# Overflow tiles of two 64-row halves on column groups, their turn moved forward, and fillers ahead of the key and value turn

## The edit

An overflow tile of 128 rows is now two halves of 64 rows, and the halves may be of two experts; `cx` counts halves, and `extra_tab` holds an expert for each of 14 halves, and behind them the number of tiles. The gate/up and down products of such a tile run as four column groups of 32 rows, two groups a half, each with its half's weights, which stand in two ring slots. The first overflow tile's gather waits for one main turn less, and its turn and copy stand in the loop at expert 15, ahead of expert 14's down product. A later tile's weights wait for all four products of the tile before it. In layer 0's end four fillers (128x512 products with no use) run after the fourth of five residual tiles is collected, ahead of the key and value turn.

```diff
-EXTRA = 2 * NTOK // 128
+HALVES = 2 * -(-(NTOK - 128) // 64)
+EXTRA = HALVES // 2
...
-        EXTRA_SLOTS = (2, 0)
+        def extra_slots(l, x):
+            return (2, 3) if l == 0 else (0, 1)
...
+            pe.wait_ge(sem("collected@0"), at("collected@0", NT - 1))
+            keep_clock(pe, 4)
             turn_pe(pe, "kv", xhat, NT, turn=TURN_KV, turned=first_heads)
...
+            def extra_turn(x):
+                pe.wait_ge(sem(f"x{l}_rows"), at(f"x{l}_rows", 16 * (x + 1)))
+                for k in range(KD):
+                    mm = pe.transpose(ps[k // 4][:, 128 * (k % 4):128 * (k % 4) + 128], xg[:, 0, 128 * k:128 * k + 128], ident)
+                mm.then_inc(sem(f"x{l}_pe"), 1)
+            def extra_gate_up(x):
+                for h in range(2):
+                    pe.wait_ge(sem(f"x{l}_w{h}"), at(f"x{l}_w{h}", 48 * (x + 1)))
+                pe.wait_ge(sem(f"x{l}_dve"), at(f"x{l}_dve", 3 * x + 1))
+                if x == 0:
+                    pe.wait_ge(sem(f"hidden@{l}"), at(f"hidden@{l}", NE - 1))
+                for k in range(KD):
+                    for g in range(4):
+                        gu = RG(extra_slots(l, x)[g // 2] * SLOT, 4096).rearrange("p (k n) -> p k n", k=KD)
+                        mm = pe.matmul(ps[2][32 * g:32 * g + 32, :], xgT[:, k, 32 * g:32 * g + 32], gu[:, k, :], start=(k == 0), stop=(k == KD - 1), tile_position=(0, 32 * g))
+                mm.then_inc(sem(f"x{l}_pe"), 1)
...
                 if e < NE - 1:
                     turn(e + 1, (e + 1) % 2, (e + 1) // 2)
+                else:
+                    pe.wait_ge(sem(f"extra_tab@{l}"), at(f"extra_tab@{l}", 1))
+                    n_extra = pe.value_load(extra_tab[0:1, HALVES:HALVES + 1], min_val=0, max_val=EXTRA)
+                    with pe.If(n_extra > 0):
+                        extra_turn(0)
                 down(e - 1, (e - 1) % 4)
             hidden_turn(NE - 1, 1)
             down(NE - 1, 3)
...
             for x in range(EXTRA):
                 with pe.If(n_extra > x):
...
+                    if x > 0:
+                        extra_turn(x)
+                    extra_gate_up(x)
...
                     for c in range(2):
                         for f in range(2):
-                            mm = pe.matmul(ps[5 + c][:, :], hT[:, f, :], dn[:, f, 512 * c:512 * c + 512], start=(f == 0), stop=(f == 1))
+                            for g in range(4):
+                                dn = RG(extra_slots(l, x)[g // 2] * SLOT + 4096, 2048).rearrange("p (f n) -> p f n", f=2)
+                                mm = pe.matmul(ps[5 + c][32 * g:32 * g + 32, :], hT[:, f, 32 * g:32 * g + 32], dn[:, f, 512 * c:512 * c + 512],
+                                               start=(f == 0), stop=(f == 1), tile_position=(0, 32 * g))
...
# VectorE, tile_counts (token_slots: one comparison each for 128 to 768 of a place in place of 128 to 512 of a rank)
-                for q in range(2, 5):
-                    link(v, v.scalar_tensor_tensor(b_, r["cnt"], 128.0 * q, a_, ALU.is_gt, ALU.add))
+                for q in range(1, HALVES // 2):
+                    link(v, v.scalar_tensor_tensor(b_, r["cnt"], 128.0 + 64 * q, a_, ALU.is_gt, ALU.add))
...
# VectorE, expert loop
                 if e < NE - 1:
                     xgT_out(e + 1)
+                else:
+                    n_extra = v.value_load(extra_tab[0:1, HALVES:HALVES + 1], min_val=0, max_val=EXTRA)
+                    with v.If(n_extra > 0):
+                        extra_xgT(0)
                 y_half(e - 1, (e - 1) % 2)
...
# SyncE, weights of the overflow tiles
-                        if x < 2:
-                            sp.wait_ge(sem(f"down@{l}"), at(f"down@{l}", NE - 3 + EXTRA_SLOTS[l] + x))
-                        else:
-                            if 4 * (x - 1) > 0:
-                                sp.wait_ge(sem(f"x{l}_pe"), at(f"x{l}_pe", 4 * (x - 1)))
-                        e = sp.value_load(extra_tab[0:1, x:x + 1], min_val=0, max_val=NE - 1)
-                        for dst, src in wload(l, e, EXTRA_SLOTS[l] + x % 2):
-                            sp.dma_start(dst, src).then_inc(sem(f"x{l}_w{x % 2}"), 16)
+                        for h, slot in enumerate(extra_slots(l, x)):
+                            if x == 0:
+                                sp.wait_ge(sem(f"down@{l}"), at(f"down@{l}", NE - 3 + slot))
+                            else:
+                                sp.wait_ge(sem(f"x{l}_pe"), at(f"x{l}_pe", 4 * x))
+                            e = sp.value_load(extra_tab[0:1, 2 * x + h:2 * x + h + 1], min_val=0, max_val=NE - 1)
+                            for dst, src in wload(l, e, slot):
+                                sp.dma_start(dst, src).then_inc(sem(f"x{l}_w{h}"), 16)
...
# GpSimd, gather of the first overflow tile
-                pool.wait_ge(sem(f"turned@{l}"), at(f"turned@{l}", NE))
+                pool.wait_ge(sem(f"turned@{l}"), at(f"turned@{l}", NE - 1))
```

More of the change, by code:

```diff
@@ L67 @@
 for _n, _w in (("ident", 128), ("before", 128), ("ones", 128), ("mean", 128), ("rev4", 4), ("expert", 16),
-               ("upto", 256), ("tile", 8), ("comb", 64), ("isc0", 1), ("isc1", 1), ("headmask", 8), ("newbias", 4 * NDEC), ("stack", 20), ("low4", 16)):
+               ("upto", 256), ("tile", HALVES), ("comb", 64), ("isc0", 1), ("isc1", 1), ("headmask", 8), ("newbias", 4 * NDEC), ("stack", 20), ("low4", 16)):
     CCOL[_n] = (_at, _w)
@@ L85, in constants @@
     t["upto"] = np.tile((e[None, :] <= e[:, None]).reshape(1, -1), (128, 1))
-    t["tile"] = np.tile(np.arange(EXTRA), (128, 1))
+    t["tile"] = np.tile(np.arange(HALVES), (128, 1))
     row_s, row_c, row_ht = p // 64, p // 16 % 2, 16 * (p // 32 % 2) + p % 16
@@ L192, in program @@
         junk = sb("junk", [128, D])
-        small = sb("small", [128, 1920])
+        small = sb("small", [128, 1800])
         ids = sb("ids", [128, NT], I32)
@@ L196, in program @@
         extra_tok = sb("extra_tok", [128, EXTRA], I32)
-        extra_tab = sb("extra_tab", [128, EXTRA + 1], I32)
+        extra_tab = sb("extra_tab", [128, HALVES + 1], I32)
         chosen = sb("chosen", [128, NT, NE], BF16)
@@ L324, in program @@
             e12=5, rs=5, rsg=5, v2=5, idf=5, gate1=5, gate2=5, OH=160, rc=10, slot=80, s1=5,
-            s2=5, cnt=16, nx=16, nx2=16, cx=16, px=16, xbase=16, cmp=128, xe=9, rank=80, ext=80, diff=80).items()}
+            s2=5, cnt=16, nx=16, nx2=16, cx=16, px=16, xbase=16, xe=HALVES + 1, rank=80, ext=80, diff=80).items()}
         r["t1"] = r["etmp"]
@@ L1302, in moe_pe @@
             down(NE - 1, 3)
-            pe.wait_ge(sem(f"extra_tab@{l}"), at(f"extra_tab@{l}", 1))
-            n_extra = pe.value_load(extra_tab[0:1, EXTRA:EXTRA + 1], min_val=0, max_val=EXTRA)
             for x in range(EXTRA):
                 with pe.If(n_extra > x):
[L1309 to L1323, removed]
+                    if x > 0:
+                        extra_turn(x)
+                    extra_gate_up(x)
                     pe.wait_ge(sem(f"x{l}_dve"), at(f"x{l}_dve", 3 * x + 2))
@@ L1326, in moe_pe @@
                         mm = pe.transpose(ps[4][:, 128 * f:128 * f + 128], hm[:, 0, 128 * f:128 * f + 128], ident)
-                    mm.then_inc(done, 1)
+                    mm.then_inc(sem(f"x{l}_pe"), 1)
                     pe.wait_ge(sem(f"x{l}_act"), at(f"x{l}_act", 3 * x + 2))
@@ L1332, in moe_pe @@
                     else:
-                        if 3 * x > 0:
-                            pe.wait_ge(sem(f"x{l}_dve"), at(f"x{l}_dve", 3 * x))
+                        pe.wait_ge(sem(f"x{l}_dve"), at(f"x{l}_dve", 3 * x))
                     for c in range(2):
                         for f in range(2):
-                            mm = pe.matmul(ps[5 + c][:, :], hT[:, f, :], dn[:, f, 512 * c:512 * c + 512], start=(f == 0), stop=(f == 1))
-                    mm.then_inc(done, 1)
+                            for g in range(4):
+                                dn = RG(extra_slots(l, x)[g // 2] * SLOT + 4096, 2048).rearrange("p (f n) -> p f n", f=2)
+                                mm = pe.matmul(ps[5 + c][32 * g:32 * g + 32, :], hT[:, f, 32 * g:32 * g + 32], dn[:, f, 512 * c:512 * c + 512],
+                                               start=(f == 0), stop=(f == 1), tile_position=(0, 32 * g))
+                    mm.then_inc(sem(f"x{l}_pe"), 1)
         def moe_act(act, l):
@@ L1371, in moe_act, with extra_silu @@
                 finish(e - 1, (e - 1) % 2)
+            act.wait_ge(sem(f"extra_tab@{l}"), at(f"extra_tab@{l}", 1))
+            n_extra = act.value_load(extra_tab[0:1, HALVES:HALVES + 1], min_val=0, max_val=EXTRA)
+            def extra_silu(x):
+                act.wait_ge(sem(f"x{l}_pe"), at(f"x{l}_pe", 4 * x + 2))
+                act.activation(sil[:, 0, :], ps[2][:, 0:DE], ACT.Silu).then_inc(sem(f"x{l}_act"), 1)
             finish(NE - 1, 1)
-            act.wait_ge(sem(f"extra_tab@{l}"), at(f"extra_tab@{l}", 1))
```

(52 more changed lines are left out.)

## The computation

```python
def hier_moe(xn, w_grp, b_grp, w_er, b_er, w_gate, w_up, w_down):
    g_logits = (xn @ w_grp + b_grp).astype(jnp.float32)
    p_grp = jax.nn.softmax(g_logits, axis=-1)
    g_idx = jnp.argmax(g_logits, axis=-1)
    p_g = jnp.take_along_axis(p_grp, g_idx[..., None], axis=-1)
    ...                                   # logits of the chosen group's four experts
    top_p, top_i = lax.top_k(p_e, TOP_K)  # TOP_K = 2
    gates = p_g * top_p / jnp.sum(top_p, axis=-1, keepdims=True)
    expert_id = g_idx[..., None] * EXPERTS_PER_GROUP + top_i
    dense_gate = ...                      # (tokens, 16)
    h = jax.nn.silu(jnp.einsum('btd,edf->btef', xn, w_gate)) * jnp.einsum('btd,edf->btef', xn, w_up)
    h = h * dense_gate.astype(h.dtype)[..., None]
    return jnp.einsum('btef,efd->btd', h, w_down)    # d 1024, f 256, 16 experts, f32

# run_trunk: layer 0 conv_module, layer 1 diff_attention; each h = h + out, then
h = h + hier_moe(rmsnorm(h, p['norm_ffn'][l]), ...)
# behind layer 0: kv = rmsnorm(h, p['norm_kv']) @ p['w_kv'];  at the end rmsnorm(h, p['norm_final'])
```

## The kernel as it stood

| | us |
|---|---|
| median of 3 runs | 1285.34 |
| profiled execution: its time, its span | 1287.24, 1285.6 |
| TensorE busy (share of the span) | 1142.5 (89%) |
| VectorE, ScalarE, GpSimd busy | 481.4, 280.7, 160.3 |
| mean granted TensorE clock | 0.952 |
| main gate/up product, L1269, 512 instructions | 225.7 |
| main down product, L1289, 256 instructions | 115.6 |
| loads of each expert weight matrix, 1 MB each | 34 in both layers |

### Its profile

How to read it: one execution, slowest core, us unless ns; L and a number is a source line. 1 busy time by engine, 2 the same in 40 slices (tenths; PEclk the granted TensorE clock), 3 DMA queues, 4 the chain that set the end, 5 groups by cost and what they waited for, 6 DMA issues and landing times.

```text
span 1285.6 us, 15053 instructions
## 1 busy us (share of the span) xinstructions
PE 1142.5 (89%) x5470; PEld 666.5 (52%) x5470; DVE 481.4 (37%) x1124; ACT 280.7 (22%) x743; POOL 160.3 (12%) x169
## 2 busy tenths in 40 slices
PE   4999989989999971999998999989899899999870
PEld 4888554454444431874586666645333544444430
DVE  3799931252212216001102777662212532221116
ACT  4004543110101112100101665642101200110102
POOL 0100320000210003000011110012320012200003
PEclk9999999979999995999999999988899899999995
DMA  9703480074999976200231555479985949999815
GB/s 310 263 1 87 105 298 20 29 273 154 301 376 379 380 271 230 106 1 33 102 101 64 197 168 197 150 286 381 380 330 180 347 129 299 375 381 378 317 51 208
DMA packets 139877, 277.55 MB, mean 216 GB/s; under 512 B 7415, under 2 KB 85656, under 8 KB 139782
## 3 DMA queue, kind: packets, MB, share of 16 engines
q1 hardware_dynamic: 117590, 198.36, 45.7%
q0 software_dynamic: 17312, 60.32, 12.7%
q10 hardware_dynamic: 4896, 17.83, 3.5%
HBM read 241.94 MB, written 35.41 MB: 216 GB/s over the span
## 4 chain that ended last, share of the span: by engine, by line
PE 76%; DMA 8%; DVE 6%; ACT 3%; issue 3%; SPq 2%; POOL 0%; POOLq 0%; ACTq 0%; DVEq 0%
PE banks L1213 19%; PE banks L1269 15%; PE banks L1289 7%; PE banks L1169 4%; PE banks L634 4%; PE banks L441 4%; PE banks L524 4%; DMA ring<-in_moe_w_down 3%; PE banks L604 2%; DMA work<-in_cache_k 2%; PE banks L1807 2%; SPq L1681 2%; PE banks L1259 2%; PE banks L534 1%; DMA work<-y_rows,slot_i 1%
## 5 line engine op out<-in xcount | busy, mean ns | idle before, releaser
L1269 PE MATMUL banks<-ring,work 128*128 128x512 f32 x512 | 225.7, 594 | 8.7 <-DVE work L1531 6.1
L1213 PE MATMUL banks<-xT,ring 128*128 128x272 f32 x768 | 179.4, 394 | 0.8 <-DVE xT L1138 0.8
L1269 PEld LDWEIGHTS banks<-ring,work 128*128 128x128 f32 x512 | 96.8, 190 | 131.3 <-issue 124.9
L1213 PEld LDWEIGHTS banks<-xT,ring 128*128 128x128 f32 x768 | 145.4, 191 | 30.1 <-DVE xT L1138 1.0
L1531 DVE TENSOR_TENSOR work<-banks,par 128x512 f32<-128x512 f32 x64 | 41.2, 685 | 212.0 <-PE banks L1259 212.0
L1289 PE MATMUL banks<-ring,work 128*128 128x512 f32 x256 | 115.6, 594 | 2.0 <-ACT work L1357 2.0
L2000 DVE SCALAR_TENSOR_TENSOR xhat<-work,par,xhat 128x512 f32<-128x512 f32 x120 | 91.1, 809 | 1.6
L1750 POOL DMA_INDIRECT work<-rows,tokrow x32 | 30.8, 964 | 413.2 <-PE banks L1259 241.5
L1289 PEld LDWEIGHTS banks<-ring,work 128*128 128x128 f32 x256 | 46.2, 191 | 48.7 <-issue 45.8
L524 PE MATMUL banks<-con,work 128*128 128x128 f32 x352 | 51.4, 289 | 12.0 <-DMA work<-in_cache_k 6.5
L1351 ACT ACTIVATE work<-banks 128x256 f32<-128x256 f32 x32 | 12.3, 384 | 225.1 <-PE banks L1269 225.1
(11 more groups left out here) (273 smaller groups left out, 1356.8 us busy)
## 6 DMA issues: line engine op xcount, KB each, us to landing
ring<-in_moe_w_gate SPq DMA_DIRECT2D x34, 1024.0 KB, 11.3
ring<-in_moe_w_up SPq DMA_DIRECT2D x34, 1024.0 KB, 14.9
ring<-in_moe_w_down SPq DMA_DIRECT2D x34, 1024.0 KB, 14.3
ring<-in_cache_v POOLq DMA_DIRECT2D x56, 512.0 KB, 9.4
work<-in_cache_k SPq DMA_DIRECT2D x44, 512.0 KB, 4.4
y_rows<-work ACTq DMA_DIRECT2D x34, 512.0 KB, 7.0
ring<-in_cache_k SPq DMA_DIRECT2D x20, 512.0 KB, 4.8
ring<-in_conv_w_pw SPq DMA_DIRECT2D x8, 1024.0 KB, 13.4
```

What stands on the lines that cost most here:

```text
L1213: mm = pe.matmul(ps[b + c][:, 0:HTOK], w, x[:, k, HTOK * c:HTOK * c + HTOK], start=(k == 0), stop=(k == KD - 1))
L1269: mm = pe.matmul(ps[2 + par_][:, :], xgT[:, k, :], gu[:, k, :], start=(k == 0), stop=(k == KD - 1))
```

## On the chip

The kernel now needs 1.0% less time.

The changed kernel takes 1274.67 us (median of 7 runs, 1270.62 to 1281.26), the kernel before 1289.49 us in the 7 runs beside and ahead of it (1282.92 to 1291.42). The ratio is 0.9895, 95% interval [0.9870, 0.9921]: 1.05% faster, or 13.5 us [10.2, 16.8] of 1289.49. The profiled executions have spans of 1285.6 and 1274.0 us, 11.6 us apart.

What follows compares the result with a forecast made beforehand. The prediction took TensorE to bound the kernel at the end of layer 1, where the change mainly acts. Its terms, 15.0 + 2.3 - 0.9 + 1.2 - 0.3 = 17.3 us saved, gave 1268 us, range 1263 to 1274.

Steps and rivals of the forecast that it cites:

- a second overflow tile: End of layer 1: the second tile, from 1233.15 to about 1248.2, goes from the path, 15.0 us off.
- the forecast's other side: End of layer 1: third half needed, some 17 us of weight loading on the path, about 1298 us; slower by over 0.5%: 0.09.
- Column groups: Overflow tile's products: four column groups cost a full product, 0.43 us per four instructions against 0.445 us for one full.
- The early turn: Layer 1's end: first overflow tile's turn and copy move behind hidden turn 14, 2.3 us off, 0.9 us put back.
- The second set of weights: Layer 1's overflow tile: needed at about 1219, issued by 1203.0, landing at most 13.0 us later, barely in time.
- The fillers: Layer 0's end: they fill TensorE's wait for the last residual rows ahead of a turn at clock 0.50, 1.2 us back.
- the copies of the turned rows: Behind the fillers: these copies hold part of the 4 us turn at clock 0.50, so only 1.2 us comes back.
- more routing instructions on VectorE: Routing on VectorE: extra instructions cost 0.3 us.
- the same sum: Whole kernel: 15.0 + 2.3 - 0.9 + 1.2 - 0.3 = 17.3 us saved.

## Looking back

### Why the prediction was right in direction and missed the time

**The main cause is as forecast: two overflow tiles became one.** The forecast was 15.0 us for a second overflow tile that leaves the path at the end of layer 1. With the rest of the change kept and one expert a tile again, the kernel took 0.9985 [0.9962, 1.0008] of the time before, where the whole change takes 0.9895 [0.9870, 0.9921], and the second tile stood on the path with 15.1 us. Both experts fit one tile: layer 1 ran one overflow tile of two halves, so the forecast's other side, a third half with late weights, did not come up.

**Column groups cost what a full product costs, as forecast.** From the convolution's product on four groups the forecast took it that a product on column groups costs as much as a full one. Measured: 7.05 us for the gate/up product's 64 instructions, against 7.12 us for 16 full ones before. The Trainium skill, TensorEngine Tiling (Array Packing), section "Key Properties", says that tiles of the array work independently and can load weights and multiply in parallel; the trace agrees, with four groups of 32 rows in the time of one product of 128.

**The early turn was sized a little low, and the weights came in time, as forecast.** For moving the first overflow tile's turn and copy forward the forecast gave 2.3 us off and 0.9 back, 1.4 net. In the kernel with one expert a tile, the stretch from expert 15's gate/up product to the last down product was 2.0 us shorter than before, since the moved turn, 0.87 us, mostly fills a wait for ScalarE that was 0.72 us before. The second set of weights was issued by 1207.8 us and landed within 13.3 us, ahead of the product at 1224.99.

**The step of the mechanism that failed: the sum left out what the change does on ScalarE ahead of expert 15's down product.** ScalarE's wait for the overflow table and its load of the tile count moved ahead of the copy that hands that product its rows. The copy starts 0.2 to 0.4 us later in each layer, in layer 0 too, which has no overflow tile. TensorE's pause ahead of the product grew from 2.0 us to 2.2 to 2.4, and in the changed kernel's profile the granted clock was 0.72 and 0.68 in the windows of the product that follows, part of it at 1.2 GHz: 5.40 us in place of 3.70, twice. That is 2.1 us in layer 0 and 1.9 in layer 1, 4.0 us of that profile, which the forecast had at zero. With the load alone put back the product took 3.70 us in both layers; with the load made three times, behind a pause of about 4 us, it took 5.4 to 6.5 us in both, in the changed kernel and in the kernel before alike. At the changed kernel's own pause the clock fell in 3 of 8 products of four kernels, so the mean cost is an estimate: 0.4 + 0.2 us of delay and 2 x 1.7 x 3/8 = 1.3 us of clock, about 1.9 us a run. The whole time does not confirm it: with the load put back the kernel took 0.9882 [0.9856, 0.9908] of the time before, against 0.9895, and with three loads, which cost 8.4 us more by the traces, 0.9903 [0.9869, 0.9937]. So the delay and the low clock are shown in the traces, and how much of the missing saving they make is not. The Trainium skill, TensorE: Matmul & The Clock Gate, section "What's actually happening", says that the gate sets the clock by how busy TensorE has been of late, and that the same kernel can meet it differently from run to run. The traces agree: in layer 0 a pause of 2.42 us was followed by products of 3.71 and 3.72 us in two kernels and of 5.40 us in another.

**The fillers: right mechanism, wrong size.** They raised the clock of the key and value turn from 0.50 to 1.00, but gave 0.4 to 0.9 us and not the forecast 1.2: from the last residual row's addition to the long key product the way is 19.60 us with them, 20.00 with them left out and 20.10 to 20.52 in the kernels built on the one before. The forecast said that the copies of the turned rows hold part of the gain back; they hold more. VectorE's first copy begins 1.36 us after the turn's first instruction at either clock (508.10 to 509.46 before, 512.31 to 513.67 after), behind VectorE instructions for the attention's lambdas that end just ahead of it. The forecast's 0.3 us for more routing instructions on VectorE do not show there: in layer 0, the way from expert 0's gate/up product to expert 2's down product, in which the routing runs on VectorE, is 40.49 us both before and after.

**The time itself, 1268 us, started from a low base.** It was 17.3 us taken from 1285.34 us, the median of three runs; with four more runs the median of the same kernel was 1289.49 us, and in two later sets 1291.47 and 1288.97. So 4.2 of the 6.7 us between the forecast and the measured 1274.67 us lie in the base. From 1289.49 the same sum gives 1272.2, inside the forecast range of 1263 to 1274; the measured time lies just above it. The forecast saving of 17.3 us is beyond the measured interval too, 10.2 to 16.8 us. In the traces the stages that the forecast named give 17.1 to 17.3 us at the end of layer 1 where the clock held (46.96 us before; 29.88 without fillers, 29.67 with the load put back) and 0.4 to 0.9 at the turn. Layer 0's delay of 0.4 us and some 1.3 us of low clock come off: an estimate of about 16 us, inside the interval.

**What stays open.** In the profiles the changed kernel was 2.6 us later at expert 14's down product in layer 0, after waits for expert weights. That start was at 466.61, 472.07 and 467.11 us in the three kernels built on the one before, and at 469.19 to 472.71 us in the five built on the changed one. The two ranges overlap, so it may be chance, but a microsecond or two that belongs to the change is not excluded. Open too is why the low clock hardly shows in the whole time. Between the end of expert 15's down product in layer 0 and its gate/up product in layer 1 the two kernels with three loads took 719.0 and 720.5 us, the other six 725.2 to 728.0. Later waits may be shorter behind a later layer 0, or these two, run later and on another chip than the other experiments, may differ for another reason; no run separates the two.

### What to carry to other kernels

Partly filled tiles that run one after the other at a stage's end can share one pass on column groups, each group with its own weights: here the pass cost no more than a full one, and a 15 us tile left the path. When a branch moves earlier, look at where every engine's table wait and count load land, also in the layer where the branch is not taken: put them in a place where that engine waits anyway, not ahead of a hand-over to the busiest engine. Here that is a reading of the traces, 0.2 to 0.4 us of delay a layer and at times 1.7 us of clock; the whole time did not tell the two places apart. And take a forecast's base from more runs than three when they spread by more than half a per cent.

### What the runs showed of the hardware that was not expected

The granted clock fell behind pauses of TensorE of no more than 2.2 to 2.4 us in some executions: 0 of 12 products behind 1.8 us, 0 of 4 behind 2.0 us, 3 of 8 behind 2.2 to 2.4 us and 4 of 4 behind about 4 us were slowed, each by 1.7 to 2.8 us. It can fall after the pause is over: in the changed kernel's layer 1 the window of the pause reads 1.00, and that of the product behind it 0.68.
